# Sixteen picks of eight tokens in a gather, and 32-column matmuls on quarters of the array, in the PEER loop of a two-layer decoder

## The diff under test

A V gather now holds all 16 picks of 8 tokens (partition 16a + k is token a's pick k); 16 such runs cover the 128 tokens. The indices and the coefficients are turned into that layout by a masked copy on VectorE and a matmul against a 0/1 matrix; VectorE copies the turned indices out of PSUM, and from the turned coefficients it makes for each run a 128x32 matrix that puts them into the columns of its 8 tokens. The matmul of a run has 32 columns, on the quarter of the array that its tokens have. Two gathers are taken together: TensorE waits for both, and then, in each PSUM bank, does the one's matmul and the other's, which are on different quarters. ScalarE's diagonals are gone. One PSUM bank is freed for the turned values by keeping one for the late modulation sums in place of two.

```diff
...
 C_HALF = C_ONES + P
-C_END = C_HALF + 2
+TOKS = P // TOPK
+RUNS = P // TOKS
+QUAD = 32
+PER_QUAD = QUAD // TOKS
+C_LOW = C_HALF + 2
+C_HIGH = C_LOW + TOKS
+C_COLUMN = C_HIGH + RUNS
+C_END = C_COLUMN + PER_QUAD * QUAD
+Z_IDX, Z_COEF = 0, RUNS
...
         uidx = sb("uidx", [P, TB, TOPK], U32)
-        vidx = sb("vidx", [P, TB, TOPK], U32)
+        vidx = sb("vidx", [P, TB, RUNS], U32)
         gexp = sb("gexp", [P, TB, TOPK])
...
         coef = sb("coef", [P, TB, TOPK])
-        diag = sb("diag", [P, VR, P])
+        spread_idx = sb("spread_idx", [P, TOKS, TOPK])
+        spread_coef = sb("spread_coef", [P, TOKS, TOPK])
+        place = sb("place", [P, TB, RUNS, QUAD])
...
         Y = [(pb[0], pb[1]), (pb[2], pb[3])]
-        Q_BANK, QS_BANK, ADA_BANK = pb[4], pb[5], (pb[6], pb[7])
+        Q_BANK, QS_BANK, ADA_BANK, Z_BANK = pb[4], pb[5], pb[6], pb[7]
+
+        def run_of(k):
+
+            return PER_QUAD * (k % (P // QUAD)) + k // (P // QUAD)
...
                         out=ring[:, UR + k % VR, :], out_offset=None, in_=v_flat,
-                        in_offset=bass.IndirectOffsetOnAxis(ap=vidx[:, t, k:k + 1], axis=0)
+                        in_offset=bass.IndirectOffsetOnAxis(ap=vidx[:, t, run_of(k):run_of(k) + 1], axis=0)
                     ).then_inc(v_in[k % VR], 16)
...
-                def diagonals(i, t, ks):
-
-                    for k in ks:
-                        hold(act, s["v_used"], i * TOPK + (V_TURN * l + k + 1))
-                        f(diag[:, k % VR, :], ident, ACT.Copy, scale=coef[:, t, k:k + 1]
-                          ).then_inc(s["diag_ready"], 1)
-
                 def body(it, i, j, last):
                     t = j % TB
-                    hold(act, s["coef_ready"], i + (GROUPS * l + 1))
                     asks = not (last and j + 3 >= SPAN)
-                    diagonals(i, t, range(12))
                     if asks:
                         query_out(i + 3)
-                    diagonals(i, t, (12,))
-                    if asks:
                         hold(act, s["idx_ready"], i + (GROUPS * l + 2))
                         scores_out(i + 3, (j + 3) % TB)
-                    diagonals(i, t, (13,))
                     if not (last and j + 2 >= SPAN):
                         gate_exp(i + 2, t)
-                    diagonals(i, t, (14, 15))
                     if last and l == 0:
...
                         v.tensor_copy(uidx[:, t, :], eidf[:, :]).then_inc(s["idx_ready"], 1)
+                        if not (isinstance(g, int) and g == 0):
+                            hold(dve, s["idx_turned"], g + GROUPS * l)
+                        v.tensor_tensor(spread_idx[:, :, :], over(eidf[:, :], TOKS), each(low_mask, TOPK), ALU.mult
+                                        ).then_inc(s["idx_spread"], 1)
...
                     chain.sync()
-                    v.scalar_tensor_tensor(coef[:, t, :], gel[:, t, :], ginv[:, t:t + 1], gexp[:, t, :],
-                                           ALU.mult, ALU.mult).then_inc(s["coef_ready"], 1)
+                    chain(v.scalar_tensor_tensor(coef[:, t, :], gel[:, t, :], ginv[:, t:t + 1], gexp[:, t, :],
+                                                 ALU.mult, ALU.mult))
+                    chain.sync()
+                    v.tensor_tensor(spread_coef[:, :, :], over(coef[:, t, :], TOKS), each(low_mask, TOPK), ALU.mult
+                                    ).then_inc(s["coef_ready"], 1)
+
+                def turn_indices(g, t):
+
+                    hold(dve, s["idx_turned"], g + (GROUPS * l + 1))
+                    v.tensor_copy(vidx[:, t, :], Z_BANK[:, Z_IDX:Z_IDX + RUNS]).then_inc(s["vidx_ready"], 1)
+
+                def placements(g, t):
+
+                    hold(dve, s["coef_turned"], g + (GROUPS * l + 1))
+                    for c in range(P // QUAD):
+                        lo = c * PER_QUAD
+                        e = v.tensor_tensor(place[:, t, lo:lo + PER_QUAD, :], column_mask,
+                                            each(Z_BANK[:, Z_COEF + lo:Z_COEF + lo + PER_QUAD], QUAD), ALU.mult)
+                    e.then_inc(s["place_ready"], 1)
...
                     t = (j + 1) % TB
+                    if last and j + 1 >= SPAN:
+                        placements(i, j % TB)
                     if not (last and j + 1 >= SPAN):
...
                             product(i + 1, t, k)
+                            if k == 0:
+                                placements(i, j % TB)
                             if k == 4:
...
                                 hold(dve, s["v_used"], i * TOPK + (V_TURN * l + VR))
-                                hold(dve, s["idx_ready"], i + (GROUPS * l + 2))
-                                v.tensor_copy(vidx[:, t, :], uidx[:, t, :]).then_inc(s["vidx_ready"], 1)
+                                turn_indices(i + 1, t)
                             if k < PICK_PARTS and not (last and j + 2 >= SPAN):
...
                 dve.sem_inc(s["u_used"], UR)
-                dve.wait_ge(s["idx_ready"], GROUPS * l + 1)
-                v.tensor_copy(vidx[:, 0, :], uidx[:, 0, :]).then_inc(s["vidx_ready"], 1)
+                turn_indices(0, 0)
                 for k in range(TOPK):
...
                 pe.wait_ge(s[f"late_in{i % 2}"], 16 * ((i - POOL_CHUNKS) // 2 + 1))
-                if i > POOL_CHUNKS + 1:
-                    pe.wait_ge(s["late_out"], i - POOL_CHUNKS - 1)
+                if i > POOL_CHUNKS:
+                    pe.wait_ge(s["late_out"], i - POOL_CHUNKS)
                 for m in range(ADA_C):
                     for k in range(KC):
-                        e = mm(ADA_BANK[i % 2][:, m:m + 1], ada_w[i % 2][:, k, m * P:(m + 1) * P], ccol[:, k:k + 1],
+                        e = mm(ADA_BANK[:, m:m + 1], ada_w[i % 2][:, k, m * P:(m + 1) * P], ccol[:, k:k + 1],
                                start=k == 0, stop=k == KC - 1)
...
-                def weigh(i, t, k):
+                def turn_index(g):
+
+                    hold(pe, s["idx_spread"], g + (GROUPS * l + 1))
+                    if not (isinstance(g, int) and g == 0):
+                        hold(pe, s["vidx_ready"], g + GROUPS * l)
+                    mm(Z_BANK[:, Z_IDX:Z_IDX + RUNS], spread_idx[:, :, :].rearrange("p a k -> p (a k)"), high_mask,
+                       start=True, stop=True).then_inc(s["idx_turned"], 1)
+
+                def turn_coef(g):
+
+                    hold(pe, s["coef_ready"], g + (GROUPS * l + 1))
+                    hold(pe, s["vidx_ready"], g + (GROUPS * l + 1))
+                    mm(Z_BANK[:, Z_COEF:Z_COEF + RUNS], spread_coef[:, :, :].rearrange("p a k -> p (a k)"), high_mask,
+                       start=True, stop=True).then_inc(s["coef_turned"], 1)
+
+                def weigh(i, t, ks):
                     uses = TOPK // VR
-                    hold(pe, v_in[k % VR], (i * uses) * 16 + 16 * (GROUPS * uses * l + k // VR + 1))
-                    hold(pe, s["diag_ready"], i * TOPK + (PICKS * l + k + 1))
+                    if ks[0] == 0:
+                        pe.wait_ge(s["place_ready"], i + (GROUPS * l + 1))
+                    for k in ks:
+                        pe.wait_ge(v_in[k % VR], (i * uses) * 16 + 16 * (GROUPS * uses * l + k // VR + 1))
                     for n in range(2):
-                        e = mm(Y[t][n][:, :], diag[:, k % VR, :], ring[:, UR + k % VR, n * 512:(n + 1) * 512],
-                               start=False, stop=False)
-                    e.then_inc(s["v_used"], 1)
+                        for k in ks:
+                            lo = QUAD * (run_of(k) // PER_QUAD)
+                            e = mm(Y[t][n][lo:lo + QUAD, :], place[:, t, run_of(k), :],
+                                   ring[:, UR + k % VR, n * 512:(n + 1) * 512],
+                                   start=False, stop=False, tile_position=(0, lo))
+                            if n == 1:
+                                e.then_inc(s["v_used"], 1)
...
                     hd = (j + 3) // TB
+                    turn_coef(i)
                     for k in range(TOPK):
...
                                            range(2 * k - 8, 2 * k - 6))
-                        weigh(i, t, k)
+                        if k % 2:
+                            weigh(i, t, (k - 1, k))
                         if asks and k == 8:
                             query_transposes(i + 3)
+                        if k == 11 and not (last and j + 2 >= SPAN):
+                            turn_index(i + 2)
                         if asks and k == 9:
...
                     query_scores(g, g // TB)
+                turn_index(0)
                 for t in range(TB):
...
                         e = mm(Y[t][n][:, :], zero_row, any_row, start=True, stop=False)
-                spread(l, GT2_ROW, GT2, ADA_BANK)
+                pe.wait_ge(s["vidx_ready"], GROUPS * l + 1)
+                spread(l, GT2_ROW, GT2, (ADA_BANK, Z_BANK))
                 pe.wait_ge(s["rep_out"], 4 * l + GT2_ROW + 1)
...
```

(14 more changed lines are left out.)

## What the kernel has to compute

```python
def peer(h, w_pq, sub_keys, u_tab, v_tab):
    q = (h @ w_pq).reshape(B, S, PEER_HEADS, 2, PEER_QDIM // 2)
    sc = jnp.einsum('bshpd,hpnd->bshpn', q, sub_keys).astype(jnp.float32)
    s1, i1 = lax.top_k(sc[..., 0, :], PEER_TOPK)
    s2, i2 = lax.top_k(sc[..., 1, :], PEER_TOPK)
    cand = (s1[..., :, None] + s2[..., None, :]).reshape(B, S, PEER_HEADS, PEER_TOPK * PEER_TOPK)
    cidx = (i1[..., :, None] * N_SUBKEYS + i2[..., None, :]).reshape(B, S, PEER_HEADS, PEER_TOPK * PEER_TOPK)
    top_s, pos = lax.top_k(cand, PEER_TOPK)
    eidx = jnp.take_along_axis(cidx, pos, axis=-1)
    gate = jax.nn.softmax(top_s, axis=-1).astype(h.dtype)
...
    def one_block(args):
        xb, e, g = args
        a = jax.nn.gelu(jnp.einsum('bqd,bqkd->bqk', xb, u_tab[e]), approximate=False)
        return jnp.einsum('bqk,bqkd->bqd', g * a, v_tab[e])
```

## The kernel as it stood

| | before |
|---|---|
| time, median of 3 runs | 2018.91 us (2016.65 to 2038.48) |
| profiled execution: its own time, span | 2030.8 us, 2029.0 us |
| PE busy | 1546.6 us (76%) |
| PEld busy | 776.8 us (38%) |
| DVE busy | 1216.6 us (60%) |
| ACT busy | 444.6 us (22%) |
| POOL busy | 1198.4 us (59%) |
| DMA: moved, mean rate | 637.36 MB, 314 GB/s |
| chain that ended last | DMA 31%, PE 27%, POOL 20%, DVE 9%, issue 9% |

### One profiled run, no edit

One profiled execution on the slowest core, in us unless ns is written; L12 is line 12 of the kernel. 1 busy time (PEld: TensorE's weight loads), 2 busy tenths in 40 slices (PEclk: granted clock), 3 DMA queues, 4 the chain that ended last, 5 costly groups with the idle time before them and its releaser, 6 DMA issues.

```text
span 2029.0 us, 15196 instructions
## 1 busy us (share of the span) xinstructions
PE 1546.6 (76%) x4470; PEld 776.8 (38%) x4470; DVE 1216.6 (60%) x3079; ACT 444.6 (22%) x1110; POOL 1198.4 (59%) x1080
## 2 busy tenths in 40 slices
PE   2853886878788868788898968478878877877677
PEld 2432654333333323355563555233333333333222
DVE  6879558656576656655322274757656666665543
ACT  0031322222222212211111332222222222222211
POOL 0247036777777767766533002477777777777773
PEclk9975786999999999998878959699999999999999
DMA  9764138999999999999969001799999999999996
GB/s 354 260 201 172 42 116 301 398 369 408 393 405 403 406 401 388 363 366 343 370 223 334 22 21 42 259 378 407 404 371 397 400 381 397 383 371 368 364 378 208
DMA packets 210546, 637.36 MB, mean 314 GB/s; under 512 B 21955, under 2 KB 71841, under 8 KB 210465
## 3 DMA queue, kind: packets, MB, share of 16 engines
q0 software_dynamic: 147456, 536.94, 69.5%
q1 hardware_dynamic: 63008, 99.45, 14.2%
HBM read 635.27 MB, written 1.05 MB: 314 GB/s over the span
## 4 chain that ended last, share of the span: by engine, by line
DMA 31%; PE 27%; POOL 20%; DVE 9%; issue 9%; ACT 2%; SPq 1%; POOLq 0%; DVEq 0%
DMA ring<-in_v_tab,vidx 27%; PE pb L1412 14%; POOL ring L474 10%; POOL ring L482 10%; PE pb L1131 3%; PE pb L1334 3%; DVE h L814 3%; PE pb L1191 2%; DVE win L917 2%; PE pb L1387 1%; DMA ring<-in_u_tab,uidx 1%; DMA wo<-in_w_ada 1%; DMA win<-in_w_in 1%; PE pb L1292 1%; DVE ring L1059 1%
## 5 line engine op out<-in xcount | busy, mean ns | idle before, releaser
L1412 PE MATMUL pb<-ring,diag 128*128 128x512 f32 x2048 | 1031.3, 631 | 312.6 <-DMA ring<-in_v_tab,vidx 310.8
L1059 DVE SCALAR_TENSOR_TENSOR ring<-ring,h 128x1024 f32<-128x1024 f32 x512 | 626.5, 1224 | 530.4 <-DMA ring<-in_u_tab,uidx 528.6
L482 POOL DMA_INDIRECT ring<-in_v_tab,vidx x512 | 562.2, 1098 | 252.1 <-PE pb L1412 160.9
L1412 PEld LDWEIGHTS pb<-ring,diag 128*128 128x128 f32 x2048 | 367.1, 196 | 874.8 <-DMA ring<-in_v_tab,vidx 591.3
L474 POOL DMA_INDIRECT ring<-in_u_tab,uidx x512 | 525.8, 1027 | 195.3 <-issue 149.1
L688 ACT ACTIVATE diag<-cst,coef 128x128 f32<-128x128 f32 x512 | 198.4, 399 | 735.1 <-PE pb L1412 725.5
L425 POOL TENSOR_TENSOR stat<-stat,cst 128x1 f32<-128x1 f32 (+1 forms) x16 | 9.5, 591 | 324.4 <-DVE stat L796 224.4
L1387 PE MATMUL pb<-wpq,hT 128*128 128x256 f32 x512 | 133.9, 392 | 11.3 <-ACT hT L720 10.2
L1387 PEld LDWEIGHTS pb<-wpq,hT 128*128 128x128 f32 x512 | 100.2, 197 | 71.3 <-issue 51.2
L1191 PE MATMUL pb<-win,hT 128*128 128x480 f32 x192 | 82.5, 590 | 4.3 <-DMA win<-in_w_in 4.3
L917 DVE SCALAR_TENSOR_TENSOR win<-win,wdT 128x256 f32<-128x256 f32 x120 | 79.2, 701 | 2.0
(11 more groups left out here) (196 smaller groups left out, 1223.0 us busy)
## 6 DMA issues: line engine op xcount, KB each, us to landing
wo<-in_w_ada SPq DMA_DIRECT2D x23, 1536.0 KB, 8.3
wpq<-in_w_pq SPq DMA_DIRECT2D x16, 1024.0 KB, 12.6
win<-in_w_in SPq DMA_DIRECT2D x2, 5760.0 KB, 21.4
wo<-in_w_o SPq DMA_DIRECT2D x2, 4096.0 KB, 13.0
ring<-in_u_tab,uidx POOLq DMA_INDIRECT x512, 6.5
ring<-in_v_tab,vidx POOLq DMA_INDIRECT x512, 6.5
lnr<-in_w_ada SPq DMA_DIRECT2D x4, 1536.0 KB, 10.8
win<-in_w_ada SPq DMA_DIRECT2D x3, 1536.0 KB, 10.6
```

Source lines behind the costliest of these rows:

```text
L482: nc.gpsimd.indirect_dma_start(out=ring[:, UR + k % VR, :], out_offset=None, in_=v_flat, in_offset=bass.IndirectOffsetOnAxis(ap=vidx[:, t, ...
L1059: v.scalar_tensor_tensor(ring[:, k % UR, :], ring[:, k % UR, :], 1.0, h[:, t, :], ALU.mult, ALU.mult, accum_out=dots[:, t, k:k + 1]).then_ ...
L1412: e = mm(Y[t][n][:, :], diag[:, k % VR, :], ring[:, UR + k % VR, n * 512:(n + 1) * 512], start=False, stop=False)
```

## A guess before measuring

The prediction took the retrieval loop to run at the pace of its gathers, with buffers given back in pairs: a turn of about 11.5 against 11.1 us, 0.4 us for 128 turns, 2019 + 51 = 2070 us, range 1985 to 2210.

## Measured

New time over old: 1.1165, so slower.

| | before | after |
|---|---|---|
| time, median of 10 runs each | 2020.88 us (2013.22 to 2038.48) | 2257.10 us (2251.49 to 2268.20) |
| ratio, 95% interval | 1 | 1.1165 (1.1127 to 1.1203) |
| profiled execution: its own time, span | 2030.8 us, 2029.0 us | 2266.6 us, 2264.8 us |
| mean granted TensorE clock, whole span | 0.915 | 0.729 |
| first to last V issue, layer 0 and layer 1 | 750.3 and 698.4 us | 868.1 and 814.4 us |

The kernel became 236 us slower. The two stretches from the first to the last V issue grew by 118 and 116 us, 234 us of the 236 us between the spans, so practically all of the loss lies in the retrieval loops.

What follows compares the result with a forecast made beforehand.

Steps and rivals of the forecast that it cites:

- the sum for a turn: Retrieval loop, V ring: 2.56 + landing + 2.4 + 0.3 us, giving 10.6 to 11.6 us against 11.1 us today.
- the disturbed stretches: Retrieval loop where the ring is the path: 8.35 us issue to landing, 2.00 us matmuls, 0.28 us to next issue.
- The pair: TensorE in the retrieval loop: eight passes, neighbouring quarters overlapping in part, estimated at five lengths of 0.49 us, 2.4 us.
- The landing: V gathers in the retrieval loop: landings shorten with fewer in flight, to 5.3 to 6.3 us; shortest in chain 5.30 us.
- The step from the first buffer's issue to its partner's: GpSimd in the retrieval loop: the first buffer waits 2.56 us more for its partner.
- an undisturbed stretch: Retrieval loop where GpSimd alone sets the pace: next V issue 2.56 us after the last, 10.24 us a turn.
- The gap from the pair's end to the next issue: Retrieval loop, from TensorE's last matmul to GpSimd's next V issue: 0.3 us of each turn.
- The case without overlap: Retrieval loop, if quarters do not overlap: a pair costs 4.0 us, the turn 12.6 us, kernel near 2210 us.
- the main figure: Retrieval loops: turn about 11.5 us against 11.1 us, 0.4 us for each of 128 turns, 51 us, giving 2070 us.
- The way to the faster side: Retrieval loop: landing 5.3 us throughout, turn 10.6 us, TensorE relieved in query steps, near 1955 us; faster by over 1%: 0.2.
- ScalarE's diagonals off the path: Retrieval loop: the change removes the 128-column diagonals from ScalarE, which is off the path.
- turning work at no cost: Group boundary: two small matmuls and under 2 us of VectorE masks per group fit before the second V gather lands.

## Review

### Why the prediction was wrong

The kernel took 2257 us, where 2070 us was predicted with an upper bound of 2210 us. The direction and the mechanism were right: buffers given back in pairs make a turn of the V ring longer than what it replaces. (A turn is the time from a V gather into a buffer to the next V gather into the same buffer, four V gathers long.) The size of that turn was not right.

**The main cause.** Two V gathers are used together, and the first holds its buffer until the second has landed and both are multiplied, in a ring of only four buffers. The loop of issue, partner's issue, landing, pair of matmuls and next issue then takes 12.8 us, longer than the 10.24 us in which GpSimd could issue four U and four V gathers and than the 11.2 us of the kernel before. GpSimd waits for buffers: 333.7 us in the kernel after, 160.9 us before. Taking the gathers one at a time, with all else of the change in place, gives 2053 us; keeping the pairs but with eight V buffers gives 2058 us; putting the paired wait alone into the kernel before costs 194 us (2220 us). The large cost needs both the pair and the shallow ring.

**The step that failed: the sum for a turn.** The prediction added the step to the partner's issue, the partner's landing, the pair and the gap to the next issue, 2.56 + landing + 2.4 + 0.3 us, and got "10.6 to 11.6 us, about 11.5 with the disturbed stretches". Measured, a turn is 12.8 us. All starts and landings of the kernel after between 1500 and 1900 us, averaged, give the terms: 2.78 + 6.50 + 2.91 + 0.66 = 12.85 us. Every one of the four is larger, and the pair most of all.

- The pair was put at 2.4 us. It is 1.91 us at full clock and 3.5 to 3.65 us at the lower level, 2.89 us in the mean. The overlap of the quarters was better than estimated and the clock worse: before a pair TensorE now idles 0.7 to 6.4 us, 2.6 us in the median, and the mean granted clock in the loop fell from 0.98 to 0.76. The prediction did not ask what idle time does to the clock.
- The landing was hoped to be 5.3 to 6.3 us. From the partner's issue to the start of the pair it is 6.5 us in the mean, above the upper end. The median of all V gathers went only from 6.5 to 6.0 us, though 12% fewer bytes a second were moved.
- The step from the first buffer's issue to its partner's was put at 2.56 us, from an undisturbed stretch. It is 2.8 us in the mean, since GpSimd's issues take 0.94 us at best and up to 2.0 us.
- The gap from the pair's end to the next issue was put at 0.3 us. It is 0.2 us where GpSimd stands waiting for the buffer, and 0.7 us in the mean of all.

A faster pair alone would not have saved the figure: with products nobody reads keeping TensorE busy, a pair took 2.24 us in the mean, less than the 2.4 us that was predicted, and the turn was still 12.3 us.

Six turns in a row of the chain of waits, from the end of a pair at 1606.90 us to that at 1684.06 us, show the same with slower pairs, five of the six near 3.6 us: 3.0 + 6.2 + 3.3 + 0.36 us is 12.9 us, and 77.16 us for six turns is 12.9 us too. The excess over 11.2 us, 1.6 us for each of 128 turns, is 205 us of the 236 us.

**How the 236 us divide.** With products nobody reads keeping TensorE busy, the clock in the loop rose to 0.91 and the kernel took 2196 us: 61 to 65 us are the clock's, somewhat more if the remaining slow pairs were gone too. About 28 us (ratio 1.0145, 1.0092 to 1.0198) are the layout and its turning work, which stay with the gathers taken one at a time. The rest, near 145 us, is the held buffer; it is what is left over, and no run measured it by itself. The clock's part comes from the shallow ring as well: with eight buffers the clock is 0.78 and slow pairs are still there, and yet the whole change costs 50 us.

**The case without overlap, put near 2210 us, which was the upper bound.** It did not come about: the quarters do overlap, eight passes in 1.91 us. The time ended beyond it all the same. One reason is that a pair at the lower clock takes 3.6 us, about what the estimate without overlap had (4.0 us): the prediction held overlap and a short pair to be the same thing. The other is in its own sum: a turn of 12.6 us with a pair of 4.0 us stands on a landing of 5.7 us, while the 11.5 us of the main figure stands on one of about 6.2 us. With 6.2 us the case without overlap comes to 13.1 us and near 2275 us, and the upper bound would have held the measured time.

**The way to the faster side, 1955 us.** It needed landings of 5.3 us throughout. None of the runs had a median under 6.0 us for its V gathers.

**ScalarE's diagonals off the path, turning work at no cost.** The first holds: ScalarE's busy time fell from 444.6 to 257.4 us and nothing was gained. The second holds nearly: VectorE's busy time grew by 42.1 us, 1.3 us a group where under 2 us was estimated, but with the gathers one at a time 28 us of loss were left. Of its cause only this is shown: in that run GpSimd's V and U issues take 1136 and 1090 ns in the mean, against 1098 and 1027 ns before, 0.10 us a couple and 52 us over 512, beside 45 us between the two profiled executions (2076 and 2031 us), in a loop that they mostly pace; with eight buffers in both kernels the same sum is 58 us beside a difference of 50 us. With the paired wait alone in the kernel before, which has none of the new layout, both together grew by 4 us only. Why the issues take longer (VectorE's added masks, the rows a gather asks for) was not tried.

### What to carry to other kernels

Before two transfers are consumed together, write down one turn of the ring: issue of the first, issue of the partner, landing, use, next issue. If it is longer than the turn of the present loop (11.2 us here), the change is slower, and a faster engine need not save it: even where a pair took 1.93 us, the turn here was 11.5 us. Then deepen the ring first, or release singly. Take the terms from means over the disturbed stretches and not from the best stretch, and use the same landing time in every case that is compared. An engine that is made faster while data arrive at the old rate idles, and its clock can take the gain back, as here from 0.98 to 0.76: price its work at the lower clock if it is on the path.

### What the runs showed of the hardware

- Two 32-column float32 matmuls on neighbouring quarters, issued in turn, ran wholly in parallel: eight passes of 512 columns in 1.91 us, where four passes on a single quarter took 1.90 us (with the gathers taken one at a time) and on the full array 1.98 us. Beyond two quarters nothing was tried.
- TensorE's busy time and its granted clock in the same 500 us of the loop: the kernel after had it busy for 284.7 us and was granted 0.76 in the mean; with the products nobody reads it was busy for 359.8 us and granted 0.91; the kernel before had it busy for 394.3 us and was granted 0.98. Busy time alone does not give the clock: with the paired wait alone in the kernel before, TensorE was busy for 375.5 us and granted 0.90. The Trainium skill, "TensorE: Matmul & The Clock Gate", section "HAM oscillation — how this bites in real kernels", tells of the same pattern, short bursts of compute between waits for transfers that let the clock fall each time. This trace agrees in part: pairs of 1.91 and 3.52 us follow one another, but the clock was not low after every wait: 22 of 62 pairs took no more than 2.0 us.
- A 512 KB indirect gather of V rows landed a median of 6.0 to 6.6 us after its issue in every run: 6.0 us where the loop moved 337 GB/s, 6.6 us where it moved 389 GB/s.
